# Mixers of a decoder layer placed between the units of its input projection

## The edit

The tiles of the input projection are computed in the order D, eight of C, A, B, six of C. D and A have no scratch any more: the eviction writes a tile to where its mixer reads it, and so it is for B, whose four heads come one after the other (q, k, v, g of a head in turn). TensorE, VectorE and ScalarE get a piece of a mixer's work after each unit of 48 matmuls: the 31-tap convolution in units 8 to 40 and its norm in 41 to 46, the 3-tap one in the units of A, retention in nine steps a head from unit 58 to 90. Only eight tiles of C still go through the scratch, and come back during the last eight units. Buffers of C are at other addresses, and the matmuls that sum C's sampled products over a head read from the new address.

```diff
+D_S, R_S, A_S, B_S, K_S = 0, 8, 16, 28, 44
+SLOTS = [D0 + GT * (1 - n % 2) + n // 2 for n in range(ND_T)]
+SLOTS += [C0 + n for n in (0, 1, 2, 3, 8, 9, 10, 11)]
+SLOTS += [A0 + GT * ((n + 1) % 3) + n // 3 for n in range(NA_T)]
+SLOTS += [B0 + GT * (n % 4) + n // 4 for n in range(NB_T)]
+SLOTS += [C0 + n for n in (4, 5, 6, 7, 12, 13)]
...
-        pt = nc.dram_tensor("proj_scratch", [P, IN_T, T], F32, kind="Internal").ap()
+        pt = nc.dram_tensor("proj_scratch", [P, NC_T, T], F32, kind="Internal").ap()
...
+        def target(n):
+
+            if n < R_S:
+                return Y[:, 12 + n // 2, :] if n % 2 else d_sg[:, n // 2, :]
+            if n < A_S:
+                return stg[:, n % 2, :]
+            if n < B_S:
+                return a_t[:, (n - A_S) % 3, :]
+            if n < K_S:
+                return (b_q, b_k, b_v, b_g)[(n - B_S) % 4]
+            return cx_in[:, SLOTS[n] - C0, :]
+
+        def evicted(n):
+            return 2 * KT + n + 3
...
+        def d_taps(dve, first, last):
+            for i in range(first, last):
+                pair, k, j = i // (2 * TAPS), i % (2 * TAPS) // 2, i // (2 * TAPS) * 2 + i % 2
...
+                    dve.wait_ge(S("d_tap"), i - 1)
+                    nc.vector.scalar_tensor_tensor(out=c, in0=x, scalar=w, in1=c, op0=ALU.mult, op1=ALU.add).then_inc(S("d_tap"), 1)
...
+        def b_pe(pe, h, step):
+            z = h % 2
+            products, updates, copies = S(f"ret_products{z}"), S(f"ret_updates{z}"), S(f"ret_copies{z}")
+            s0 = B_S + 4 * h
+            if step == 2:
+                pe.wait_ge(evac, evicted(s0))
+                if h:
+                    pe.wait_ge(S(f"ret_updates{1 - z}"), ret(RET_DVE, h - 1, "xc"))
+                swap_halves(pe, b_q).then_inc(products, 1)
+            if step == 4:
+                pe.wait_ge(evac, evicted(s0 + 1))
+                pe.wait_ge(updates, ret(RET_DVE, h, "rq"))
+                swap_halves(pe, b_k).then_inc(products, 1)
...
+            if step == 7:
+                pe.wait_ge(updates, ret(RET_DVE, h, "vsc"))
+                for c in range(nrc):
+                    last = nc.tensor.matmul(mp[:, 2, c * RC:(c + 1) * RC], b_kn[:, c, :], b_vn[:, c, :], start=True, stop=True)
+                last.then_inc(products, 1)
+                for b in range(NS):
+                    last = nc.tensor.matmul(mp[:, b // 4, b % 4 * P:(b % 4 + 1) * P], b_sel[0:NS, b, :], b_vs[0:NS, :], start=True, stop=True)
+                last.then_inc(products, 1)
...
+        def b_dve(dve, h, step):
...
+            if step == 10:
+                dve.wait_ge(copies, ret(RET_ACT, h, "std"))
+                V.reciprocal(b_t, b_t).then_inc(updates, 1)
+                mine("inv")
+                V.tensor_tensor(b_o, b_o, b_t, ALU.mult).then_inc(updates, 1)
+                mine("on")
+                V.tensor_tensor(b_o, b_o, b_rot, ALU.mult).then_inc(updates, 1)
+                mine("og")
+                V.tensor_tensor(Y[:, 4 + h, :], b_o, b_g, ALU.mult).then_inc(updates, 1)
+        def heads_at(u):
+
+            return [(h, u - 2 * (B_S + 4 * h)) for h in range(GT) if 2 <= u - 2 * (B_S + 4 * h) <= 10]
+
+        def pe_in(pe, u):
+            if u == 41:
+                d_mean(pe)
+            if u == 43:
+                d_var(pe)
+            if u == 60:
+                pe.wait_ge(S("b_loaded"), 16 * 6)
+            for h, step in heads_at(u):
+                b_pe(pe, h, step)
+
...
+        def act_in(act, lane, u):
+            if u % 2 == 0 and R_S < u // 2 <= A_S:
+                m = u // 2 - 1 - R_S
+                act.wait_ge(evac, evicted(R_S + m))
+                act.dma_start(pt[:, SLOTS[R_S + m] - C0, :], stg[:, m % 2, :]).then_inc(S(f"stored{m % 2}"), 16)
...
+            for h, step in heads_at(u):
+                b_act(act, h, step)
+            if u == 92:
+                act.wait_ge(S("ret_updates1"), ret(RET_DVE, GT - 1, "y"))
+                act.wait_ge(S("ret_stored"), 32 * GT)
+                act.wait_ge(S("stored0"), 16 * (2 * KT + 8) // 2 + 16)
+                act.wait_ge(S("stored1"), 16 * (2 * KT + 8) // 2 + 16)
+                for c in (0, 8):
+                    act.dma_start(cx_in[:, c:c + GT, :], pt[:, c:c + GT, :]).then_inc(S("c_loaded"), 16)
+                for t, n in ((c_sh, "st_shift"), (c_wa, "lora_wa"), (c_g2, "lora_g2")):
+                    act.dma_start(t, A[n]).then_inc(S("c_loaded"), 16)
+
+        def dve_in(dve, lane, u):
+            if u % 4 == 3 and u < 4 * GT:
+                d_gated(dve, u // 4)
+            if 8 <= u < 8 + TAPS:
+                d_taps(dve, GT * (u - 8), GT * (u - 7))
+            if u in (39, 40):
+                d_sample_taps(dve, lane, u - 39)
+            if u == 42:
+                d_center(dve)
+            if u == 44:
+                d_scale(dve, lane)
+            if u == 46:
+                dve.wait_ge(S("d_sig"), GT + 1)
+                dve.wait_ge(S("d_z"), GT)
+                nc.vector.tensor_tensor(Y[:, 12:16, :], d_c, d_t, ALU.mult).then_inc(S("d_done"), 1)
+            if u % 2 and A_S <= u // 2 < B_S:
+                j, part = (u // 2 - A_S) // 3, (u // 2 - A_S) % 3
+                if part == 1:
+                    a_gated(dve, j)
+                if part == 2:
+                    a_taps(dve, lane, j)
+            for h, step in heads_at(u):
...
+            nc.vector.tensor_tensor(halves(target(n)), gphalf(n % 2), halves(rstdx[:, :]), ALU.mult).then_inc(evac, 1)
...
-            act.dma_start(cx_in, pt[:, C0:C0 + NC_T, :]).then_inc(S("c_loaded"), 16)
...
-                    last = nc.tensor.matmul(mp[:, q, :], blk[:, :], work[:, 4096 + 512 * q:4096 + 512 * (q + 1)], start=True, stop=True)
+                    last = nc.tensor.matmul(mp[:, q, :], blk[:, :], wk(in0 + 4096 + 512 * q, 512), start=True, stop=True)
...
-            d_act(act, lane)
-            a_act(act, lane)
-            b_act(act, lane)
...
-            d_pe(pe)
-            pe.wait_ge(S("d_done"), 1)
-            b_pe(pe)
-            pe.wait_ge(S("b_done"), 1)
...
-            d_dve(dve, lane)
-            a_dve(dve, lane)
-            b_dve(dve, lane)
...
-                        load(A[name], i * RING + s, i * RING + (u0 + s), s)
+                        n = i * RING + s
+                        load(A[name], 2 * SLOTS[n // 2] + n % 2 if name == "w_in" else n, n + u0, s)
...
-                gemm_tile("x", n, 2 * KT, U_IN)
+                gemm_tile("x", n, 2 * KT, U_IN, then=lambda q, n=n: pe_in(pe, 2 * n + q))
...
-            store_loop(IN_T, 2 * KT, U_IN, lambda n: pt[:, bass.ds(n, 1), :].rearrange("p a t -> p (a t)"), T, "stored")
...
+            for u in range(2 * IN_T):
+                split(u // RING, U_IN + RING, u % RING)
+                act_in(act, lane, u)
...
-                stage_tile(n, 2 * KT, U_IN, T, rstdx)
+                if n == A_S:
+                    dve.wait_ge(S("d_u"), 1 + 2 * GT)
+                    nc.vector.memset(a_up[:, :, 0:2], 0.0).then_inc(S("a_u"), 1)
+                dve_in(dve, lane, 2 * n)
+                evict(dve, n)
+                dve_in(dve, lane, 2 * n + 1)
```

More of the change, by code:

```diff
@@ new lines, in program @@
+        d_up = wk(in0, GT, TAPS - 1 + NP)
+        d_us = wk(in0 + 2168, GT, NS, TAPS)
+        d_w = wk(in0 + 3160, GT, NS, TAPS)
+        d_c = wk(in0 + 4152, GT, T)
+        d_t = wk(in0 + 6232, GT, T)
+        d_sg = wk(OFF_Y + 8 * T, GT, T)
+        a_t = wk(in0 + 8312, 3, T)
+        a_us = wk(in0 + 9872, GT, 3, NS)
+        a_up = wk(OFF_Y + 8 * T, GT, 2 + NP)
+        b_q, b_k, b_v, b_g = (wk(in0 + T * n, T) for n in range(4))
+        b_cos, b_sin, b_rot = (wk(in0 + T * n, T) for n in range(4, 7))
@@ new lines, in program @@
+        b_s, b_kn, b_vn, b_sc, b_qd = (wk(in0 + 7 * T + NP * n, NP // RC, RC) for n in range(5))
+        b_st = wk(in0 + 6200, NS, P)
+        b_sel = wk(in0 + 7224, NS, P)
+        b_dmat, b_qdec, b_kdec = (wk(in0 + 8248 + NP * n, GT, RC) for n in range(3))
+        b_t = wk(in0 + 9784, T)
+        b_o = wk(OFF_MISC + T + 2 * 2 * P, T)
+        b_vs = wk(OFF_MISC + T + 2 * 2 * P + T, P)
+        cx_in = wk(in0, NC_T, T)
+        gam = [float(1 - 2.0 ** (-5 - h)) for h in range(GT)]
+        nrc = NP // RC
@@ new lines, in evicted, with d_mean, d_var @@
+        def evicted(n):
+            return 2 * KT + n + 3
+        def d_mean(pe):
+            pe.wait_ge(S("norm_src"), 1)
+            for j in range(GT):
+                for h, (c0, c1) in enumerate(two_halves):
+                    last = nc.tensor.matmul(mp[:, h, 0:H2], ones[:, :], d_c[:, j, c0:c1], start=(j == 0), stop=(j == GT - 1))
+            last.then_inc(S("norm_mean"), 1)
+        def d_var(pe):
+            for j in range(GT):
+                pe.wait_ge(S("norm_sq"), j + 1)
+                for h, (c0, c1) in enumerate(two_halves):
+                    last = nc.tensor.matmul(mp[:, 2 + h, 0:H2], ones[:, :], d_t[:, j, c0:c1], start=(j == 0), stop=(j == GT - 1))
+            last.then_inc(S("norm_var"), 1)
```

(257 more changed lines are left out.)

272 lines of the change are left out of this document (59 added, 213 removed).

## The computation

```python
def token_mixers(h, st, p, pos0):
    proj = h @ p['w_in']                      # 2048 x 6400: 50 tiles of 128 output channels
    pa, pb, pc, pd = jnp.split(proj, [A_COLS, A_COLS + B_COLS, A_COLS + B_COLS + C_COLS], axis=-1)
    # A, 12 tiles: y_a = a_b * causal_dwconv(a_c * a_h, 3 taps)
    # B, 16 tiles: 4 heads of retention: rotary q/k, chunks of 128, state 128x128 a head, norm, swish gate
    # C, 14 tiles: RWKV-7 time mixing (token shift, low-rank decays, a chunked delta rule over the tokens)
    # D,  8 tiles: y_d = silu(layernorm(causal_dwconv(d1 * sigmoid(d2), 31 taps) + bias))
    y = jnp.concatenate([y_a, y_b, y_c, y_d], axis=-1) @ p['w_out']
```

## Where the time went without the edit

| what | before |
| --- | --- |
| time, median of 2 runs | 3657.66 us |
| time of the profiled execution | 3654.85 us |
| its span | 3653.0 us |
| PE busy | 3206.3 us (88%) |
| DVE busy | 1033.8 us (28%) |
| ACT busy | 814.2 us (22%) |
| POOL busy | 1245.8 us (34%) |
| mean granted TensorE clock | 0.936 of full speed |

### One profiled run, no edit

How to read it: one execution, slowest core, us unless ns; L and a number is a source line. 1 busy time by engine, 2 the same in 40 slices (tenths; PEclk the granted TensorE clock), 3 DMA queues, 4 the chain that set the end, 5 groups by cost and what they waited for, 6 DMA issues and landing times.

```text
span 3653.0 us, 63305 instructions
## 1 busy us (share of the span) xinstructions
PE 3206.3 (88%) x28882; PEld 3095.9 (85%) x28882; DVE 1033.8 (28%) x1334; ACT 814.2 (22%) x1021; POOL 1245.8 (34%) x520
## 2 busy tenths in 40 slices
PE   7999999970261596998998999999999999999997
PEld 6999999970241385998886999999999999999997
DVE  6400000019546565323213232121111111212123
ACT  5421111110111021222112232222222222222121
POOL 6864444430000000342222434444444444444442
PEclk9999999985665798999999999999999999999998
DMA  6653333341301000324555222222222222222222
GB/s 235 207 176 116 116 114 116 116 128 3 126 26 60 12 4 3 124 92 173 191 185 196 90 86 93 93 93 92 92 90 92 93 93 93 93 93 93 93 93 77
DMA packets 145739, 379.93 MB, mean 104 GB/s; under 512 B 25152, under 2 KB 66880, under 8 KB 142656
## 3 DMA queue, kind: packets, MB, share of 16 engines
q1 hardware_dynamic: 109904, 312.58, 25.7%
q10 hardware_dynamic: 35568, 63.31, 5.0%
HBM read 343.52 MB, written 32.32 MB: 103 GB/s over the span
## 4 chain that ended last, share of the span: by engine, by line
PE 85%; DVE 9%; DMA 2%; ACT 1%; ACTq 1%; issue 1%; SPq 0%; POOL 0%; DVEq 0%
PE gp L1250 75%; DVE work L335 2%; PE gp L701 1%; PE mp L701 1%; PE mp L258 1%; PE mp L693 1%; PE mp L1052 1%; DVE work L283 1%; PE gp L1297 1%; PE mp L1035 1%; DMA work<-in_cache_v 1%; DMA work<-in_cache_k 0%; PE mp L1064 0%; PE mp L483 0%; DMA work<-in_consts 0%
## 5 line engine op out<-in xcount | busy, mean ns | idle before, releaser
L1230 POOL TENSOR_TENSOR lo<-raw,hi 128x1024 fp32r<-128x1024 f32 x516 | 1245.6, 2417 | 2364.7 <-ACT hi L1365 2364.3
L1250 PE MATMUL gp<-xh,hi 128*128 128x260 f32 x5120 | 1453.2, 284 | 11.4 <-DVE xl L1622 8.6
L1250 PE MATMUL gp<-xh,lo 128*128 128x260 f32 x5120 | 1450.3, 283 | 0.0
L1250 PE MATMUL gp<-xl,hi 128*128 128x260 f32 x5120 | 1445.5, 282 | 0.0
L1365 ACT ACTIVATE hi<-raw 128x1024 fp32r<-128x1024 f32 x516 | 546.7, 1060 | 2076.5 <-PE gp L1250 2038.9
L1250 PEld LDWEIGHTS gp<-xh,hi 128*128 128x128 f32 x5120 | 967.5, 189 | 20.5 <-issue 18.3
L1250 PEld LDWEIGHTS gp<-xh,lo 128*128 128x128 f32 x5120 | 966.8, 189 | 0.0
L1250 PEld LDWEIGHTS gp<-xl,hi 128*128 128x128 f32 x5120 | 966.7, 189 | 0.1
L1250 PE MATMUL gp<-uh,lo 128*128 128x260 f32 x2048 | 578.7, 283 | 0.0
L1250 PE MATMUL gp<-uh,hi 128*128 128x260 f32 x2048 | 578.3, 282 | 0.0
L1250 PE MATMUL gp<-ul,hi 128*128 128x260 f32 x2048 | 576.6, 282 | 0.0
(11 more groups left out here) (284 smaller groups left out, 2122.0 us busy)
## 6 DMA issues: line engine op xcount, KB each, us to landing
raw<-in_w_up SPq DMA_DIRECT2D x128, 512.0 KB, 3.3
raw<-in_w_down SPq DMA_DIRECT2D x128, 512.0 KB, 3.2
raw<-in_w_in SPq DMA_DIRECT2D x100, 512.0 KB, 3.3
raw<-in_w_k SPq DMA_DIRECT2D x32, 512.0 KB, 3.4
raw<-in_w_v SPq DMA_DIRECT2D x32, 512.0 KB, 4.0
raw<-in_w_out SPq DMA_DIRECT2D x32, 512.0 KB, 3.3
raw<-in_w_q SPq DMA_DIRECT2D x32, 512.0 KB, 5.9
work<-in_cache_k SPq DMA_DIRECT2D x32, 512.0 KB, 7.3
```

Of the source, the lines that this page charges most:

```text
L1230: nc.gpsimd.tensor_tensor(lo[:, s, :], raw[:, s, :], hi[:, s, :].bitcast(F32), ALU.subtract).then_inc(lo_ready, 1)
L1250: last = nc.tensor.matmul(gp[:, par, h, 0:c1 - c0], w, m[:, c0:c1], start=a, stop=b)
```

## Timing with the edit

Change in run time: -6.8%.

The changed kernel takes 3410.69 us (median of 2 runs, 3408.96 to 3412.43) where the kernel before took 3657.66 us: a ratio of 0.9325 with a 95% interval of 0.9285 to 0.9365, or 247 us less.

A forecast was written before the change was run, and what follows sets the result against it. The prediction took TensorE to bound the input projection, with a 312 us serial chain behind it before mixer C. Its terms: 3657.7 - 312 + 46 (small products) + 10 (hand-overs and waits) = 3402 us, range 3380 to 3435 us.

The forecast's parts named there:

- All of the 312 us should go: Between the projection's last matmul (798.7 us) and mixer C's start (1110.5 us): the whole serial stretch leaves the path, minus 312 us.
- VectorE has room: In the input projection: a tile of two units, 11.5 us, takes eight taps of 0.66 us beside one eviction.
- TensorE's small products at half their old 92.4 us, 46 us: Between projection units: products that took 92.4 us at granted clock 0.56 cost half at 2.4 GHz, adding 46 us.
- 10 us for hand-overs and waits: Between some 40 steps and the large matmuls, plus short VectorE waits at head ends: 10 us added.
- 56 us forecast: Added to the projection: 46 us of TensorE's small products and 10 us of hand-overs and waits.
- C itself and all behind it should last as before: From mixer C on: no change in time, since C also began with TensorE at a low clock before.
- The way to the other side: In the projection: small matmuls bring the lower clock, adding up to 570 us, ending near 3970 us; chance of slower 0.01.

## Looking back

### Why the prediction was right

The prediction was 3402 us, 3380 to 3435 us, faster; the time is 3410.7 us. The main cause of the outcome: the mixers D, A and B and the loads of C were a serial stretch between the input projection and mixer C, in which no large product ran, and the change hid it under the projection's matmuls. The start of mixer C moved from 1110.6 to 858.9 us, by 251.7 us. That this stretch was on the path in full is shown by the kernel before with the three mixers left out: 3361.2 us, 293 us less. That the hiding comes from spreading the work over the units, and not from the new order of the tiles or the round trips through the scratch that are gone, is shown by the changed kernel with the 124 instructions (taps) of the 31-tap convolution in one burst: TensorE then waited 79.3 us in one place, and the time rose by 80 us to 3491.0 us.

Point by point:

- "All of the 312 us should go", from the last matmul of the projection to mixer C's first instruction: right. 0.8 us are left of them, and the chain holds neither the mixers' VectorE work nor the loads.
- "VectorE has room": right. With taps of 2 columns instead of 512, which takes 100 us of work off VectorE, the time was 3408.4 us, the same. But the price of a tap was not 0.66 us: the group of 120 took 139.0 us and not 79.6 us, since GpSimd now works beside it. It did not matter, as four taps, 4.6 us, still fit a unit of 5.74 us.
- TensorE's small products at half their old 92.4 us, 46 us: the term that was too small. They take 54.4 us in the chain. One clock, 0.56, read from a window from 930 to 1000 us, was put on all groups. But 22.5 us of the 92.4 had run near full speed already: 3.8 us of the convolution's norm (from 912.8 us, granted clock 1.00) and the 18.7 us of scores, outputs and state updates in the middle of retention, where a window of the kernel before shows 0.96 as granted clock, while the next one stood at 0.50 (busy us of PE, PEld, DVE, ACT, POOL, then the clock):

```profile
998.00:1024.00 26.00, 17.53 (x138) 15.97 (x137) 12.84 (x29) 3.90 (x4) 0.00 (x0) 0.96 0.10 39
1025.00:1055.00 30.00, 27.92 (x81) 18.59 (x81) 9.72 (x34) 0.00 (x0) 0.00 (x0) 0.50 0.16 70
```

  The 32 records of the scores took 3.85 us before and 3.56 us now, hardly less. The products of the samples, which had run at 0.50, went from 14.0 us (16 records of 512 columns) to 7.9 us (the same columns, as 64 records of 128). To keep the 22.5 us and halve the other 69.9 gives 57.4 us, an estimate from these rows that is nearer to the 54.4 us.
- 10 us for hand-overs and waits: too large. 59.3 - 54.4 leaves 5 us: 1.3 us are one wait, 1.5 us one unit at the low clock, and the rest units of large matmuls that last 0.1 to 0.2 us longer behind a small group. With more than half of the small products of three heads left out and the same hand-overs, these heads took 21.7 us less and the time fell to 3386.3 us: it is the products' own time that counts, about 7 us of it a head there. The two errors nearly cancelled, by luck: 56 us forecast, 59.3 us measured.
- C's first VectorE instruction came 251.7 us earlier, where 312 - 56 gives 256 us.
- "C itself and all behind it should last as before": off by 5.9 us, the larger part of the 8.7 us that the prediction was short. Two of its pieces are plain in the chain: one VectorE instruction of 14 columns took 2.2 us and not 0.2 us (below), and ScalarE loads an activation table a second time, 1.28 us, between Tanh and Sigmoid at C's start. In the kernel before, retention's Sigmoid was the last function ahead of C, and neither Tanh nor Sigmoid had a load in front of it in C; now the last head's Sqrt is, Tanh has a load (hidden) and so has Sigmoid. The Trainium skill, page "ScalarE: Activation LUTs", section "Table sets: the hidden batching unit", says that tables come in sets and that tanh is in the set of sigmoid as well as in that of exp; the trace agrees in so far as Tanh needed no load behind a Sigmoid. That behind the Sqrt both had a load, though one set has both, the trace shows and does not explain. The kernel before without D, A and B has the same second load in its chain, and not the slow instruction, and gave back 1.6 us. Another 1.7 us are in the 40 products of 512 columns in C (29.8 us in the chain before, 31.5 us after). These differ from kernel to kernel (29.5 to 31.9 us busy in the six), at a granted clock of 0.64 to 0.70 where it was read, so this piece may be chance as much as the change. A microsecond is left unexplained.
- The way to the other side, that small matmuls between the units would bring the low clock for the whole projection: it did not come. The mean granted clock was 1.00 over the 630 us. It came once for 3.2 us, in which the clock was 0.50, and that cost 1.5 us.

### What to carry to other kernels

When one engine has a long stretch to itself and others a serial chain behind it, deal the chain out in pieces after each unit of the long stretch, each piece about one unit behind what it needs (no run here tried a shorter distance): here 312 us of chain came to cost 59 us, and a piece that is too large for its slot (the 124 taps together) costs nearly its full length. What comes back is the long engine's own share of the chain; price it product by product at the clock of its new place, from rows that ran at that clock. Then look at the first instructions of the stage that now follows at once: engines that used to be idle by then are not.

### What the runs showed of the hardware

VectorE and GpSimd can shut each other out for a whole instruction. At mixer C's start in the changed kernel (timeline: start, length, engine and line), GpSimd and then VectorE:

```profile
853.60 2.39 POOL L1380 TENSOR_TENSOR lo<-raw,hi 128x1024 fp32r<-128x1024 f32 x1 [3.35 <-ACT hi L1515]
859.33 9.42 POOL L1380 TENSOR_TENSOR lo<-raw,hi 128x1024 fp32r<-128x1024 f32 x1 [3.34 <-ACT hi L1515]
```

```profile
858.94 7.61 DVE L959 TENSOR_TENSOR work<-work 128x7154 f32<-128x7154 f32 x1
866.59 2.20 DVE L960 TENSOR_SCALAR work<-work 128x14 f32<-128x14 f32 x1
```

GpSimd's subtraction, 2.39 us a moment before, took 9.42 us: it began at 859.3 us, under VectorE's instruction of 7.61 us, and ended at 868.75 us, 2.2 us after that one. In these 2.2 us VectorE's next instruction, of 14 columns, stood for 2.20 us; in the kernel before, with GpSimd idle, it took 0.18 us. The Trainium skill, page "SBUF — State Buffer", section "SBUF: two separate sides", says that VectorE and GpSimd share a pair of ports as an exclusive lock, which an instruction holds to its end, and that it concerns VectorE's instructions in a two-port mode and those with two inputs in SBUF. This trace agrees, with the numbers just given. The taps, which have two such inputs, show it too: 120 took 139.0 us beside GpSimd's instructions and 79.6 us without them, some 2 us more for each of about 31 units, a little less than GpSimd's 2.39 us. Four VectorE instructions of only 8 columns took 2.37 us each there. Not every VectorE instruction is held up. A reciprocal with one input took 3.40 us four times, and the first of the four began at 632.1 us, under GpSimd's instruction from 630.18 to 632.57 us. The instruction of 14 columns has one input too and was held up; the trace does not show in which mode an instruction ran. The line has the shortest, median and longest in ns, then the first and last start:

```profile
L590 DVE RECIPROCAL work<-work x4: 3402/3403/3403, 632.1 to 808.7; 128x520 f32<-128x520 f32 x4
```

Small float32 products between large ones left TensorE's granted clock high almost throughout: with 54 us of them within 630 us, its mean stayed at 1.00. The exception is the unit of 7.48 us, in which the clock was 0.50 for 3.2 us while TensorE had work all the time. It came once in each of the three kernels with all the small products, each time in the unit behind the 16 records of the sample products, but behind a different head (7.48, 7.49 and 7.47 us). In the kernel with more than half of the small products of three heads left out, and in the kernel before, no unit of the projection took so long. What sets it off is not shown. With the taps in one burst and no work for TensorE from about 466 us on, its clock stood at 0.50 in the windows from 480 us, and was back to a mean of 0.80 in the window from 540 to 560 us, in which TensorE started again.
